# A two-layer latent mixer on 8 cores: two weight splits, one pair of modulation rows and two stacks are given other places in the order

## The chip, the cores and the metric

The kernel runs as one program on the 8 NeuronCores of a Trainium2 chip. Each core computes 128 of the 1024 latent tokens and needs nothing from the others: it reads a window of tokens around its own and recomputes what it shares with its neighbours. The time is that of one execution on the device, in microseconds (us), and the slowest core counts.

## The reference, cut to what matters

Two layers work on a latent stream (1024 tokens, 1024 channels) and on 256 context tokens. In each layer, for a stream `x` with its condition `c`:

```python
shift, scale, gate = split(silu(c) @ w_mod[l] + b_mod[l], 3)
h = rms_norm(x, norm_w[l]) * (1 + scale) + shift
B, C, u, z_a, q, k, v, z_b, g_a, g_b = split(h @ w_in[l])
y_a = (B * conv3(C * u)) * silu(z_a)                  # 512 channels
y_b = attention(rope(q), rope(k), v, sink) * silu(z_b)  # 8 heads, 2 key heads
m = sigmoid(g_a) * (y_a @ w_a_out) + sigmoid(g_b) * (y_b @ w_b_out)
x = x + gate * (m @ w_o)
```

Latent queries read the keys of their own block of 128 tokens, of the block on either side, and all 256 context keys. After layer 1 only the latent stream is left, through a last RMSNorm.

## The kernel before, in words

**Tiling.** Channels lie on the 128 partitions, tokens on the free axis. Every weight is cut into tiles of 128x1024 float32 (512 KB); a tile is loaded by one DMA on SyncE's queue into a numbered slot of SBUF and is used once. A tile of layer 0 is then split: ScalarE copies it, rounded, into a "high half" (line 849), and VectorE subtracts that from the tile for a "low half" (line 1147). TensorE multiplies both halves with activations that are split in the same way, three matmuls for each tile of 128 channels (lines 1527 to 1529). In layer 1 most tiles are multiplied unsplit in float32, against the core's own 128 tokens (line 1537); only v and k of layer 1, which need 384 latent and 256 context tokens, are split.

**One list sets the order.** `Plan.build` writes a list of items, and every engine walks through it in that order, each doing its own share of an item. What matters here:
- `slot`: one projection of a weight tile into a bank of PSUM. The banks are used in a ring of four, and TensorE may begin a slot only when the reader of the bank's last content (ScalarE or VectorE) has taken it.
- `row`: two tiles of `w_mod`, 32 small matmuls into columns of one bank, `pM` (line 1566). Four pairs make the group of layer 0's gates, six a group of layer 1. `modsum` (line 1579) adds a finished group up into other columns of the same bank, and `modv` on VectorE (line 1279) reads the sums there. A row that comes after a `modv` in the list waits for it (`modv_ready`).
- `stat` (line 1627 on TensorE, a square root on ScalarE at line 914), `rstd` (a reciprocal on VectorE, line 1153), `own` and `norm`: the RMSNorm of layer 1. `norm` makes, for a channel tile, a scaled copy on VectorE (line 1159), the high half of the activations on ScalarE (line 974) and the low half on VectorE (line 1180).
- q of layer 1 is copied from PSUM by ScalarE (line 888) and rotated by VectorE (lines 1110 to 1116). `stack` puts rotated keys or queries into the form of the score matmuls, high half on ScalarE (lines 867 to 881), low half on VectorE (lines 1129 to 1135); `scores` (line 1658) waits for them. `fill(n)` puts n slots of further projections into the list.

**The passage from layer 0 to layer 1** stands in the list in this order: the last slots of w_o, `stat` for the latent tokens, `modsum` and `modv` of layer 1, `rstd`, `own`, two more slots of w_o, `added` (the sum of squares of the context tokens, line 1171), then `norm` for the latent tokens in five pieces (1, 1, 2, 2, 2 channel tiles) with the four q slots between them and the second `stat` and a load of ScalarE's function table (line 924) after the second piece; then C, zb, U and Z of the convolution with four pieces of the context's `norm` between them; then v, k, B, v, k, the stacks and the turned v; then zb, C, U, Z again and the first `scores`.

**Where a split is done.** `Plan.number` gives each split tile the item after which ScalarE makes its high half (as soon as the last user of its place has ended) and the item after which VectorE makes its low half (the next slot or norm). For v of layer 1 these are the slot of w_o tile 5 for the context and that of tile 6; for k those of tile 6 and tile 7. Each load goes out in the order in which tiles are first touched, and a slot of SBUF is free again when a split tile's low half has been made or an unsplit tile has been multiplied.

**Where rows go.** `modulate(n)` adds to a credit at certain places of layer 0. Where it reaches 2, it puts the next pair of w_mod tiles into the list, and ahead of that the `modsum` of a group that is complete. The group of layer 0's gates is complete after the pair at the twelfth of the 20 attention steps; its `modsum` and `modv` stand two steps later, right ahead of the first row pair for layer 1.

Of the kernel before, what the change touches and what calls it, by code (L numbers as in the profile page):

```python
# [76 lines left out]
MID = 5  # L77


M_ORDER = [(d, n) for d in range(KT - 2) for n in range(2)] + [(d, n) for n in range(2) for d in (KT - 2, KT - 1)]  # L80


# [77 lines left out]
class Plan:  # L160
# [46 lines left out]
    def build(self):  # L207
        it = self.items
        due = []
        for layer in range(DEPTH):  # L210
# [6 lines left out]
            credit = [0]  # L217
# [8 lines left out]
            def fill(n):  # L226

                while n > 0 and (begun or todo):
                    if not begun:
                        kind, i = todo.pop(0)  # L230
                        begun.extend(self.tile(kind, layer, i))
                    slot = begun.pop(0)
                    if slot[1].kind == "Z" and not begun:
                        convolve()
                    it.append(slot)
                    if slot[1].kind == "U" and not begun:
                        conv.append(slot[1])
                    n -= 1 if slot[1].kind != "wa" or layer else 0.5

            def convolve():  # L240
                if conv:
                    it.append(("conv", conv.pop()))

            def modulate(n=1):

                credit[0] += n
                while firsts and credit[0] >= 2:
                    credit[0] -= 2
                    if due:
                        it.append(("modsum", due.pop()))  # L250
                        if it[-1][1].tiles()[-1].layer == 0:
                            it.append(("modv", 0, 2 * KT, 3 * KT))
                    at, i, size = firsts.pop(0)
                    pair = self.pair(at, i, i + 1, size)
                    it.append(("row", pair))
                    if len(pair.group.pairs) == size:
                        due.append(pair.group)

            def queries(pair):

                slots = self.tile("q", layer, pair)
                return slots, [("stack", slots[0][1], n) for n in range(len(slots))]

            if layer == 0:

                k, v = self.tile("k", 0, 0), self.tile("v", 0, 0)
                slots, stacks = queries(0)
                keys = k[0][1]
                early = [self.pair(0, j, KT + j) for j in range(KT)]

                def rows_at(j):
                    return [("row", early[j])] if j < KT else []

                def summed(j):
                    return [("modsum", early[j].group), ("modk", j), ("norm0", j)] if j < KT else []

                def first(kind, j):
                    return [("first", kind, j)]

                it += [("square", j) for j in range(KT)]  # L280
                it += [("stat", 0, 0), ("rstd", 0, 0), ("table",)] + rows_at(0) + [("spread",)] + summed(0)
                it += first("k", 0) + rows_at(1) + summed(1) + rows_at(2) + first("k", 1) + summed(2)
                it += first("v", 0) + first("v", 1) + rows_at(3) + first("k", 2) + summed(3) + first("v", 2)
                it += first("q", 0) + rows_at(4) + first("q", 1) + summed(4) + first("k", 3) + first("q", 2)
                it += first("v", 3) + rows_at(5) + first("q", 3)
                for j in range(4, KT):
                    it += summed(j + 1) + first("k", j)
                    it += first("v", j) + rows_at(j + 2) + first("q", j) if j < KT - 1 else first("q", j) + first("v", j)
                it += k + slots + v + [("stack", keys, 0)]
                fill(1)  # L290
                it.append(("stack", keys, 1))
                fill(1)
                it += [("stack", keys, 2), ("vturn", 0)] + stacks
                fill(3)
                modulate()
                blocks, n_fill = [1, 2, 3, CTX_BLK, CTX_BLK + 1], (2, 1)
            else:
                v, k = self.tile("v", 1, 0), self.tile("k", 1, 0)
                keys = k[0][1]
                qs = [queries(pair) for pair in range(3)]  # L300
                it += [("added", 0, 0), wo[KT - 3][1], ("stat", 1, 0)]
                while due:
                    it.append(("modsum", due.pop(0)))
                it += [("modv", 1, 0, 3 * KT), ("rstd", 1, 0), ("own",), wo[KT - 2][1]]
                qs.append(queries(3))
                it += [wo[KT - 1][1], ("added", 0, 1), ("norm", 1, 0, 0, 1)] + qs[0][0] + [("norm", 1, 0, 1, 2)]
                it += [("stat", 1, 1), ("table",)] + qs[1][0] + [("norm", 1, 0, 2, 4)] + qs[2][0]
                it += [("norm", 1, 0, 4, 6)] + qs[3][0] + [("norm", 1, 0, 6, 8), ("rstd", 1, 1)]
                for n in range(0, KT, 2):
                    fill(1)  # L310
                    it.append(("norm", 1, 1, n, n + 2))
                it += [v[0], k[0]]
                fill(1)
                it += [v[1], ("stack", keys, 0), k[1], ("vturn", 1)]
                fill(2)
                it.append(("stack", keys, 1))
                it += qs[0][1]
                fill(2)
                blocks, n_fill = [2], (4, 3)
            for pair in range(PAIRS):  # L320
                for block in blocks:
                    st = self.step(layer, pair, block)
                    it.append(("scores", st))
                    stacks = []
                    if layer and pair + 1 < PAIRS:
                        stacks = qs[pair + 1][1]
                    if layer == 0 and block == blocks[-1] and pair + 1 < PAIRS:
                        fill(len(begun))
                        slots, stacks = queries(pair + 1)
                        it += slots  # L330
                    else:
                        fill(n_fill[0])
                    it += [("turn", st)] + stacks
                    if conv:
                        convolve()
                    elif layer == 0 and not stacks:
                        modulate(1)
                    fill(n_fill[1])
                    it.append(("av", st))
                    if layer == 0 and stacks:  # L340
                        fill(1)
            while begun or todo:
                fill(1)
                modulate()
            if layer == 0:
                it.append(("ysplit", 0))
            for i in range(KT // 2):
# [4 lines left out]
                if i == KT // 2 - 1 and layer == 0:  # L352
                    split = [("msplit", d, n) for d, n in M_ORDER]
                    it += split[:6] + [wb[0]] + split[6:10] + [wb[2]] + split[10:13] + [wb[1]] + split[13:14]
# [15 lines left out]
    def number(self):  # L370
# [6 lines left out]
        for n, item in enumerate(self.items):  # L377
# [24 lines left out]
            if item[0] == "slot":  # L402
                t, part = item[1], item[1].parts[item[2]]
# [33 lines left out]
        for t in self.split:  # L437
            if t.u < len(placed):
                after, low = placed[t.u]
            else:  # L440
                after = self.split[t.ws_before()].ends
                low = next(n for n in range(after + 1, len(self.items)) if self.items[n][0] in ("slot", "norm"))
            self.low_after.setdefault(low, []).append(t)
            self.split_after.setdefault(after, []).append(t)
            t.begins = after
# [67 lines left out]
def build(nc, plan, xs_in, xo_in, vec_in, cos_in, sin_in, mask_in, wt, out):  # L513
    stack = ExitStack()
    with stack:
# [151 lines left out]
        def m_before(layer, d, n):  # L667
            return M_ORDER.index((d, n)) if layer == 0 else 2 * KT + d

# [1064 lines left out]
def build_program(plan, shapes):  # L1734
    nc = bass.Bass("TRN2", target_bir_lowering=False)
    ins = [nc.dram_tensor(n, shapes[n], F32, kind="ExternalInput").ap() for n in _INS]
    out = nc.dram_tensor("out", (P, KT, BLK), F32, kind="ExternalOutput").ap()
    build(nc, plan, *ins, out)
    return nc
# [48 lines left out]
```

## Time and profile before

| | |
|---|---|
| time, median of 2 runs | 734.9 us (722.94 and 746.86) |
| the profiled execution's own time | 721.98 us |
| its span on the slowest core (6) | 720.2 us |
| spans of the other cores | 702.0 to 720.0 us |
| TensorE busy, core 6 | 681.5 us, 95% of the span |
| VectorE busy | 382.6 us, 53% |
| ScalarE busy | 262.6 us, 36% |
| chain that ended last | 83% TensorE, 6% VectorE, 3% ScalarE |

Busy time is the share of the span in which an engine worked on at least one instruction. The table says that TensorE has work nearly always; what can be had without less work is the 5% in which it hasn't, and the time that its clock takes from it. The time of an execution is 1.8 us more than the span of its slowest core.

### The profile page before, as it was taken

How to read it: one execution, taken by the hardware profiler on the slowest of the kernel's cores; microseconds unless marked ns; L12 is line 12 of the kernel's file. 1: busy time of each engine (PE TensorE's matmuls, PEld its weight loads, DVE VectorE, ACT ScalarE, POOL GpSimd, SP SyncE). 2: the span in 40 equal slices, each digit the busy share in tenths (PEclk: the TensorE clock that was granted, in tenths of full speed). 3: DMA queues.
4: the chain of work that ended last, by engine and by line, in shares of the span. 5: the costliest groups of instructions: out<-in, count | busy, mean ns of one | idle time of the engine just before them, and what ended most of it. 6: DMA issues, size and time to landing. Idle time of an engine off the chain costs nothing.

```text
span 720.2 us, 15271 instructions; the slowest of 8 cores (702.0 to 720.2 us)
## 1 busy us (share of the span) xinstructions
PE 681.5 (95%) x5338; PEld 658.5 (91%) x5338; DVE 382.6 (53%) x856; ACT 262.6 (36%) x583; POOL 1.7 (0%) x11
## 2 busy tenths in 40 slices
PE   3599999999999999999999999999998999999995
PEld 2488998999999999899999999998998999999995
DVE  0366976577566676466554343426337765544212
ACT  4454833434434434243433311243214443223022
POOL 0000000000000000000000000000000000000000
PEclk9799999999999999999999999999999888888887
DMA  8975130311313113322224975352452537555640
GB/s 231 339 225 175 44 102 34 118 60 59 117 61 117 60 59 118 117 59 61 88 93 130 307 233 163 112 137 60 137 159 76 158 106 230 186 176 188 211 137 29
DMA packets 26617, 94.91 MB, mean 132 GB/s; under 512 B 2864, under 2 KB 4528, under 8 KB 26416
## 3 DMA queue, kind: packets, MB, share of 16 engines
q1 hardware_dynamic: 26400, 91.32, 41.3%
q10 hardware_dynamic: 144, 2.63, 1.1%
q8 instruction: 45, 0.74, 0.4%
q14 instruction: 28, 0.23, 0.1%
HBM read 93.41 MB, written 0.52 MB: 130 GB/s over the span
## 4 chain that ended last, share of the span: by engine, by line
PE 83%; DVE 6%; issue 4%; ACT 3%; DMA 2%; SPq 1%; DVEq 0%; ACTq 0%
PE pp L1527 18%; PE pp L1529 17%; PE pp L1528 17%; PE pp L1537 14%; PE pS L1672 3%; PE pM L1566 2%; DMA mid<-wt 2%; PE pS L1658 2%; PE pS L1659 2%; PE pp L1683 2%; PE pp L1684 2%; PE pS L1566 1%; DVE hf L1159 1%; PE pp L1618 1%; PE pp L1613 1%
## 5 line engine op out<-in xcount | busy, mean ns | idle before, releaser
L1527 PE MATMUL pp<-hS,ws 128*128 128x256 f32 (+2 forms) x768 | 241.0, 314 | 3.1 <-DVE hS L1180 1.5
L1529 PE MATMUL pp<-hS,ws 128*128 128x256 f32 (+2 forms) x768 | 238.3, 310 | 0.0
L1528 PE MATMUL pp<-hS,ws 128*128 128x256 f32 (+2 forms) x768 | 237.8, 310 | 0.0
L1527 PEld LDWEIGHTS pp<-hS,ws 128*128 128x128 f32 x768 | 145.4, 189 | 6.9 <-issue 6.9
L1528 PEld LDWEIGHTS pp<-hS,ws 128*128 128x128 f32 x768 | 145.9, 190 | 0.0
L1529 PEld LDWEIGHTS pp<-hS,ws 128*128 128x128 f32 x768 | 145.8, 190 | 0.0
L1147 DVE TENSOR_TENSOR ws<-raw,ws 128x1024 fp32r<-128x1024 f32 x48 | 58.6, 1220 | 11.7 <-ACT ws L849 11.5
L849 ACT ACTIVATE ws<-raw 128x1024 fp32r<-128x1024 f32 x48 | 50.6, 1055 | 31.9 <-PE pp L1529 31.7
L1018 ACT ACTIVATE tg<-pp 128x384 f32<-128x384 f32 (+2 forms) x48 | 18.5, 385 | 104.8 <-PE pp L1529 73.0
L1445 DVE TENSOR_TENSOR pt<-pS,pt 128x512 fp32r<-128x512 f32 (+1 forms) x56 | 31.4, 608 | 22.1 <-ACT pt L1072 22.1
L1527 PE MATMUL pp<-yS,ws 128*128 128x256 f32 (+1 forms) x128 | 40.8, 319 | 0.0
L1528 PE MATMUL pp<-yS,ws 128*128 128x256 f32 (+1 forms) x128 | 40.3, 315 | 0.0
L1529 PE MATMUL pp<-yS,ws 128*128 128x256 f32 (+1 forms) x128 | 40.3, 315 | 0.0
L1537 PE MATMUL pp<-h_own,more 128*128 128x128 f32 (+1 forms) x288 | 40.2, 308 | 0.0
L1537 PEld LDWEIGHTS pp<-h_own,more 128*128 128x128 f32 x288 | 39.3, 223 | 0.0
L1537 PE MATMUL pp<-h_own,raw 128*128 128x128 f32 (+1 forms) x272 | 38.7, 309 | 0.0
L1537 PEld LDWEIGHTS pp<-h_own,raw 128*128 128x128 f32 x272 | 37.7, 222 | 0.2
L1059 ACT ACTIVATE sinkexp<-sinkin 128x2 f32<-128x2 f32 x24 | 4.9, 203 | 84.1 <-DVE sinkin L1428 84.1
L1374 DVE SCALAR_TENSOR_TENSOR tg<-tg,pp 128x384 f32<-128x384 f32 (+2 forms) x24 | 10.1, 420 | 43.7 <-PE pp L1529 24.6
L1062 ACT ACTIVATE prob<-pS,negm 128x640 f32<-128x640 f32 (+1 forms) x48 | 32.5, 682 | 0.3
L1419 DVE TENSOR_REDUCE mx<-pS 128x2 f32<-128x1280 f32 (+1 forms) x24 | 29.3, 1219 | 5.7 <-PE pS L1659 5.6
L1658 PE MATMUL pS<-kS,q_st 128*128 128x384 f32 (+3 forms) x92 | 29.6, 340 | 0.6 <-DVE q_st L1135 0.6
(204 smaller groups left out, 1034.2 us busy)
## 6 DMA issues: line engine op xcount, KB each, us to landing
raw<-wt SPq DMA_DIRECT2D x100, 512.0 KB, 4.4
mid<-wt SPq DMA_DIRECT2D x35, 512.0 KB, 7.1
more<-wt SPq DMA_DIRECT2D x27, 512.0 KB, 4.7
xs<-xs_in SPq DMA_DIRECT2D x4, 642.0 KB, 9.4
x<-xs_in ACTq DMA_DIRECT2D x1, 2568.0 KB, 16.9
early<-wt SPq DMA_DIRECT2D x2, 512.0 KB, 19.8
xo<-xo_in SPq DMA_DIRECT2D x4, 254.0 KB, 10.2
out<-h_own SPq DMA_DIRECT2D x2, 256.0 KB, 2.9
```

The lines of the kernel that those rows point to most:

```text
L849: act.activation(halves(t, 0), raw_tile(t), ACT.Copy).then_inc(w_hi, 1)
L1062: act.activation(prob[:, h, 0:st.W], pS[:, h * st.W:(h + 1) * st.W], ACT.Exp, bias=negm[:, b, h:h + 1], scale=SCALE, accum_out=rsum[:, b, ...
L1147: dve.tensor_tensor(halves(t, 1), raw_tile(t), halves(t, 0).bitcast(F32), ALU.subtract)\
L1419: dve.tensor_reduce(mx[:, b, :], pS[:, 0:2 * st.W].rearrange("p (h w) -> p h w", h=2), AX.X, ALU.max).then_inc(mx_ready, 1)
L1445: dve.tensor_tensor(pt[:, 1, cols], pS[:, cols], pt[:, 0, cols].bitcast(F32), ALU.subtract).then_inc(pt_lo, 1)
L1527: pe.matmul(o, hi, a[:, 0, k, c], start=first, stop=False)
L1528: pe.matmul(o, hi, a[:, 1, k, c], start=False, stop=False)
L1529: last = pe.matmul(o, lo, a[:, 0, k, c], start=False, stop=end)
L1537: last = pe.matmul(o, raw_tile(t)[:, at:at + P], a, start=first, stop=end)
L1566: last = pe.matmul(rows_of(group)[g * ROWS:(g + 1) * ROWS], silu_p[:, k, at:at + ROWS], raw_tile(t)[:, k * P:(k + 1) * P], start=(k < GROU ...
L1658: pe.matmul(o, q, kS[:, 0, g, key:key + n], start=True, stop=False)
L1672: last = pe.transpose(pS[:, at:at + BLK], prob[:, h, t * BLK:(t + 1) * BLK], ident[:])
```

## The change

Three edits of the order; no instruction is added or left out.

```diff
+KV_SPLIT = {"v": ((0, 1), (4, 6)), "k": ((1, 2), (6, 8))}
...
                 while firsts and credit[0] >= 2:
-                    credit[0] -= 2
                     if due:
                         it.append(("modsum", due.pop()))
                         if it[-1][1].tiles()[-1].layer == 0:
                             it.append(("modv", 0, 2 * KT, 3 * KT))
+                            return
+                    credit[0] -= 2
                     at, i, size = firsts.pop(0)
                     pair = self.pair(at, i, i + 1, size)
                     it.append(("row", pair))
...
                 it += [v[1], ("stack", keys, 0), k[1], ("vturn", 1)]
-                fill(2)
+                fill(1)
                 it.append(("stack", keys, 1))
                 it += qs[0][1]
-                fill(2)
+                fill(3)
...
                 after = self.split[t.ws_before()].ends
-                low = next(n for n in range(after + 1, len(self.items)) if self.items[n][0] in ("slot", "norm"))
+                if t.layer:
+                    after, low = (self.items.index(("norm", 1, 0) + blocks) for blocks in KV_SPLIT[t.kind])
+                else:
+                    low = next(n for n in range(after + 1, len(self.items)) if self.items[n][0] == "slot")
```

- **Rows.** After the `modsum` and `modv` of layer 0's gates, `modulate` returns without a row and keeps its credit. The row pair for tiles 0 and 1 of layer 1 goes to the next place, after the turn of the second attention step further on.
- **Halves.** ScalarE makes the high half of v after the first piece of layer 1's latent `norm` and that of k after the second; VectorE makes the low half of v after the fourth piece and that of k after the fifth. Both tiles are first touched later, so their loads and the slots that the tiles behind them get are other ones.
- **Stacks.** The stacks of the context's keys and of the first queries stand behind one slot of fill (zb) rather than two (zb and C). The number of slots ahead of the first `scores` of layer 1 is four in both.

## Rows read from the trace of the kernel before

**Rows 1.** Spans and mean granted TensorE clock of three cores.
```profile
core 3: 702.0 us, clock 0.987
core 6: 720.2 us, clock 0.945
core 7: 720.0 us, clock 0.944
```

**Rows 2.** Stretches, core 6: start:end, length, busy PE, PEld, DVE, ACT, POOL, PEclk, DMA, GB/s.
```profile
300.00:304.60 4.60, 4.60 (x44) 4.40 (x37) 0.00 (x0) 0.00 (x0) 0.00 (x0) 0.63 0.71 240
...
320.00:482.00 162.00, 162.00 (x1321) 158.21 (x1321) 68.31 (x134) 48.26 (x93) 0.00 (x0) 1.00 0.51 150
...
556.00:560.00 4.00, 4.00 (x23) 3.94 (x23) 2.25 (x8) 1.41 (x4) 0.00 (x0) 0.64 0.80 218
...
602.00:660.00 58.00, 58.00 (x433) 56.78 (x433) 28.70 (x81) 15.40 (x45) 0.00 (x0) 0.81 0.58 182
```

**Rows 3.** The first of these stretches on core 7, same columns.
```profile
300.00:304.60 4.60, 3.37 (x46) 3.20 (x47) 1.01 (x4) 0.04 (x1) 0.00 (x0) 1.00 0.41 125
```

**Rows 4.** TensorE in order of time: start us, us, operation [idle before <-releaser].
```profile
299.84 1.08 PE L1566 MATMUL pM<-raw,silu_p 128*32 128x128 f32 x32 [1.76 <-DVE modv L1279]
```

**Rows 5.** VectorE in order of time, around the sums of layer 0's gates.
```profile
298.75 0.69 DVE L1445 TENSOR_TENSOR pt<-pS,pt 128x512 fp32r<-128x512 f32 x1 [0.46 <-ACT pt L1072]
299.36 0.23 DVE L1279 SCALAR_TENSOR_TENSOR modv<-pM,vec 128x8 f32<-128x8 f32 x2
```

**Rows 6.** Loads of weight tiles: issues, KB each, median us to landing.
```profile
raw<-wt SPq DMA_DIRECT2D x100, 512.0 KB, 4.4
```

**Rows 7.** VectorE, a low half of w_a; from the chain, the second turn behind.
```profile
319.41 1.23 DVE L1147 TENSOR_TENSOR ws<-raw,ws 128x1024 fp32r<-128x1024 f32 x1
...
330.94 1.09 PE pS L1672 x10
```

**Rows 8.** TensorE in order of time, from the last slots of layer 0.
```profile
555.83 0.67 PE L1627 MATMUL pS<-acc,ones 128*128 128x256 f32 x2 [3.01 <-DVE acc L1171]
...
573.03 0.46 PE L1527 MATMUL pp<-hS,ws 128*128 128x384 f32 x1 [1.47 <-DVE hS L1180]
...
584.60 0.40 PE L1527 MATMUL pp<-hS,ws 128*128 128x256 f32 x1
...
601.10 0.46 PE L1658 MATMUL pS<-kS,q_st 128*128 128x384 f32 x1 [0.63 <-DVE q_st L1135]
```

**Rows 9.** ScalarE in order of time, the same stretch.
```profile
545.02 1.05 ACT L849 ACTIVATE ws<-mid 128x1024 fp32r<-128x1024 f32 x1
545.97 0.56 ACT L914 ACTIVATE acc<-pS,eps 128x384 f32<-128x384 f32 x1
...
553.92 0.42 ACT L1031 ACTIVATE tg<-x 128x256 f32<-128x256 f32 x1 [0.46 <-DVE x L1389]
...
556.72 0.26 ACT L888 ACTIVATE q_raw<-pp 128x128 f32<-128x128 f32 x1
...
572.52 0.26 ACT L991 ACTIVATE cb<-pp 128x130 f32<-128x130 f32 x1
...
594.22 0.28 ACT L1000 ACTIVATE th<-pp 128x128 f32<-128x128 f32 x1 [1.26 <-PE pp L1537]
...
596.72 1.69 ACT L867 ACTIVATE kS<-k_raw 64x256 fp32r<-64x256 f32 x4
```

**Rows 10.** VectorE in order of time, the same stretch.
```profile
554.01 1.22 DVE L1147 TENSOR_TENSOR ws<-raw,ws 128x1024 fp32r<-128x1024 f32 x1
555.15 0.42 DVE L1171 TENSOR_TENSOR acc<-acc,tg 128x256 f32<-128x256 f32 x1
...
557.45 0.28 DVE L1110 TENSOR_TENSOR q_out<-q_raw,cos_s 128x128 f32<-128x128 f32 x1
...
562.04 0.29 DVE L1110 TENSOR_TENSOR q_out<-q_raw,cos_s 128x128 f32<-128x128 f32 x1 [1.33 <-ACT q_raw L888]
...
583.95 0.29 DVE L1343 SCALAR_TENSOR_TENSOR th<-th,pp 128x128 f32<-128x128 f32 x1 [0.18 <-DVE cv L1214]
```

## The prediction, made before the changed kernel was run

> **What bounds the kernel now.** I read the spans and clocks of the cores first, then the page's busy times, TensorE's timeline wherever it was idle, and the timelines of the engines that it waited for. TensorE has work in 95% of the span, so an edit of the order can gain only what TensorE waits, and what its clock loses behind a wait. The change touches two places where it waits. One is the sum of layer 0's gates: 1.76 us until VectorE has read the sums [rows 4]. The other is the passage to layer 1, with three waits on core 6: 3.01 us ahead of the second `stat`, 1.47 us ahead of v, 0.63 us ahead of the first scores [rows 8]. Together 6.87 us, 1.0% of the span. From there to the end TensorE runs without waits that matter, so what it gains or loses before the scores arrives at the end.
>
> The clock is the other part of the reading. All of layer 0 runs at a granted clock of 1.00; in layer 1 core 6 has 0.81, between the two levels of 1.2 and 2.4 GHz [rows 2]. Core 3, whose mean is 0.987, ends at 702.0 us; core 6, at 0.945, at 720.2 [rows 1]. No edit changes the work behind this, so I carry it over and let the range hold it.
>
> **Rows edit.** Today the row pair waits for `modv_ready`. VectorE comes to `modv` only after the low part of a turn that ends at 299.44 [rows 5]. After the change TensorE goes from `modsum` straight to w_a's next slot, which goes to another bank that was read long before; the next thing it needs from VectorE is that same turn's low part, 24 matmuls later. The row pair itself, 1.08 us, is paid as before, two steps further on, where `modv` is long past. Its two loads now reuse slots that low halves of ga and wa free. The later of these ends at 319.41 + 1.23 = 320.6 [rows 7]; with 4.4 us to land [rows 6] the tile is there at 325.0, six us ahead of the turn at 330.94 behind which the row now stands [rows 7]. That is the cover; without it the wait would come back there. So the edit is worth the wait, **-1.76 us**.
>
> Behind that wait, core 6 shows a clock of 0.63 for 4.6 us, which is 4.6 x 0.37 = 1.70 us more [rows 2]; core 7 has 1.00 behind the same wait [rows 3]. The Trainium skill (TensorE: Matmul & The Clock Gate, "HAM oscillation — how this bites in real kernels") says that a wait between matmuls can send the clock to its low level, so that the next work starts slow and the gap is paid twice. By that rule core 6's gain here would be 3.46 us rather than 1.76. The trace agrees on core 6 and not on core 7, and core 7 ends 0.2 us before core 6 [rows 1], so the slowest core gains 1.76. That is what I take.
>
> **Halves edit, what it gives.** Ahead of the square root of the first `stat`, ScalarE makes v's high half; without it the root starts at 545.02, not 545.97 [rows 9]: 0.95 us, passed on by the reciprocal, `own` and all that VectorE does next. Each low half holds VectorE for 1.14 us (from 554.01 to the next start, 555.15 [rows 10]). The one of v goes whole: 1.14. Without that of k, the last `added` would start once its square is there, 553.92 + 0.42 + 0.1 = 554.44, not 555.15 [rows 9, 10]: 0.71. Sum 2.80: the wait for `stat` falls from 3.01 to about 0.2, and the norms start 2.80 us sooner.
>
> **Halves edit, what it takes back.** The norms are a chain between VectorE and ScalarE, and the rotations of q stand in VectorE's queue between them.
> - v's high half now stands in ScalarE's queue ahead of the copy of the first q: 1.05 less 0.08 of overlap = 0.97. That copy ends at 556.98 and VectorE takes it at 557.45 [rows 9, 10]; of those 0.47 us a handover needs 0.09, so 0.38 hides and 0.59 is paid.
> - k's high half stands ahead of the second square root, the table load and the copy of the second q. VectorE already waits 1.33 us for that copy [rows 10], so all 0.97 is paid.
> - v's low half stands in VectorE's queue ahead of the last rotation and the last two norms: 1.14.
>
> Together 2.70. What waits for the end of this chain is v's first slot: it needs the bank of C, which ScalarE copies behind the last norm, at 572.52 [rows 9]. (The profile puts the 1.47 us down to VectorE; by the list it is this copy, which ends 0.25 us before v starts.) It now comes 0.10 us sooner. The wait in front of `stat` has moved to here.
>
> Then k's low half, another 1.14 behind the last latent norm, delays the context's norms and the convolution by 1.14 - 0.10 = 1.04. The second slot of v needs the bank of Z, which VectorE reads at 583.95 for 0.29 us; with 0.26 for the handover to TensorE (the `added` ends at 555.57, `stat` starts at 555.83 [rows 8, 10]) that slot would start at 585.54, not at 584.60 [rows 8]: **+0.94 us**. Loads: the tile of the second C waits for k's low half, about 574.4, and with 4.4 us to land [rows 6] is there at 579, before v's second slot; those of U, Z and B behind it on SyncE's queue have the time of v, k and the stacks. Z and B of the first tile take slots that w_o frees near 550, and come sooner. I put the loads at nothing.
>
> **Stacks edit.** The stack of the context's keys starts behind zb's tanh, which ends at 594.50, rather than at 596.72 [rows 9]: 2.2 us sooner, more than the 0.63 us that the scores wait [rows 8]. Four slots stand ahead of them either way, so this wait goes: **-0.63 us**; late next is TensorE itself. C's copy, now behind the stack, frees a bank that is wanted only after the scores.
>
> **Sum.** -1.76 + 0.94 - 0.63 = -1.45 us on the slowest core. Against the profiled execution: core 7's 720.0 - 1.45 + 1.78 (721.98 less the span of 720.2) = **720.3 us**. That execution lies 0.96 us under the lower of the two runs shown and 12.9 under their median, which is the middle between 722.94 and 746.86; I forecast against its like. Bounds: the rows edit lies between 0 (the wait comes back elsewhere) and -3.46; the other two between -5.11 (all three waits go) and 4.22 - 2.80 + 1.70 = +3.1 (all four pieces paid, and a spell of low clock as in [rows 2]). I take the middle because the chain is readable step by step. That makes 713.4 to 725.1.
>
> **Rivals.**
> - *The halves fit into gaps* (chance 0.12). ScalarE is idle around the norms' pieces, and if q's copies and rotations had more slack than I read, the 2.80 us would stay. Then 1.47 and 0.63 go as well: 721.98 - 0.2 - 1.76 - 5.11 = about 715. Against it: VectorE's 1.33 us wait for the very copy behind which k's high half now stands [rows 10].
> - *The clock answers the longer wait* (chance 0.13; the other side). TensorE now reaches v some three us early and stands there, as it stood ahead of `stat`; behind that wait core 6 had 0.64 for four us [rows 2], but there the next stop hid it. Behind v and k little hides it. One spell costs 1.70, one more behind the wait for Z's bank as much again: 720.3 + 3.4 = 723.7. It decides once more than the 1.45 gained is paid, that is with the first spell that nothing absorbs.
> - *The clock of layer 1 stays at 1.00* (0.10). All cores end as core 3 did: 702 to 703.
> - *The lower clock comes earlier* (0.15), as in a run of 746.86: 24.9 us more at 0.81 is some 106 us of earlier start (24.9 / 0.235). Then about 745, or 733 as the middle with a run of the first kind.
> - The rest, 0.50, is the forecast: 718 to 723.
>
> **Numbers.** Only clock cases leave 713 to 725. The range of 702 to 736 takes in the third rival and a median that mixes the fourth with the forecast, and leaves out some 0.1 to 0.2. A measurement of this kernel tells about 2% from no change, and 1.45 us is 0.2%. Faster by over 2%: the third rival, and a median set against 734.9, 0.19. Slower by over 2%: the fourth where it falls on the changed kernel alone, 0.09. Within: 0.72.
>
> **What would show it.** Right: no wait between `modsum` and w_a's slot; a wait ahead of the second `stat` under 0.5 us; waits ahead of zb, U, Z and v that add up to four to six us; the start of v within 0.3 us of 573 less what the rows edit saved; the second slot of v about 0.9 us late against it; no wait ahead of the scores. Wrong: a row pair that waits for its tile; v's start some two us or more sooner; a clock near 0.6 behind the wait for v; a wait for a tile of layer 1.

## The result, and the profile after

The changed kernel takes **704.97 us** in the median of 11 executions, the kernel before 723.04 in the median of 10 beside it; the ratio is 0.9728, 95% interval 0.9712 to 0.9743. 720.3 was forecast, with a range of 702 to 736. Cores leave the full clock in neighbouring pairs (0-1, 2-3, 4-5, 6-7): a pair that has left it ends near 719 us, one that hasn't near 701. The ratio sets the executions of the changed kernel in which no pair left it against the kernel before, in each of whose executions here one did (721.79 us and more), and the counts of pairs below leave out the 10 executions over 740 us, in which pairs are low for longer. "8 of 56 pairs fell" means 14 executions with 4 pairs each; so many fell in the changed kernel here, in the 11 executions of the median and three more.

The profiled execution took 702.69 us. Spans and mean granted clocks of three cores:

```profile
core 2: 700.9 us, clock 0.985
core 3: 700.7 us, clock 0.981
...
core 6: 700.1 us, clock 0.981
```

From the page, TensorE's busy time and the clock in 40 slices of the span (tenths of full speed):

```profile
PE 660.7 (94%) x5338; PEld 636.4 (91%) x5338; DVE 382.4 (55%) x856; ACT 262.2 (37%) x583; POOL 1.7 (0%) x11
...
PEclk9879999999999999999999999999999999999998
```

Core 6 ended at 720.2 us with a clock of 0.945 [rows 1], and now at 700.1 with 0.981. TensorE has the same matmuls and is busy for 660.7 us, 20.8 less than the 681.5 of before; the clock never stays low. So most of the gain of 18 us is clock; what the order of the work is worth beside it is measured below, at about 2 us. For the order, TensorE's timeline on core 2, which has no spell of low clock in this execution (start us, us, operation, idle before and releaser):

```profile
300.13 0.29 PE L1584 MATMUL pM<-vec,rows_s 128*128 128x16 f32 x2
300.27 0.42 PE L1532 MATMUL pp<-yS,ws 128*128 128x384 f32 x1
...
329.82 1.08 PE L1571 MATMUL pM<-raw,silu_p 128*32 128x128 f32 x32
...
542.68 0.81 PE L1632 MATMUL pS<-acc,ones 128*128 128x384 f32 x2
...
552.13 0.67 PE L1632 MATMUL pS<-acc,ones 128*128 128x256 f32 x2 [0.94 <-DVE acc L1176]
...
563.43 2.03 PE L1542 MATMUL pp<-h_own,mid 128*128 128x130 f32 x16 [1.32 <-ACT q_raw L893]
567.18 2.02 PE L1542 MATMUL pp<-h_own,more 128*128 128x128 f32 x16 [1.72 <-ACT q_raw L893]
572.16 0.41 PE L1532 MATMUL pp<-hS,ws 128*128 128x384 f32 x1 [2.96 <-DVE hS L1185]
...
577.86 0.41 PE L1532 MATMUL pp<-hS,ws 128*128 128x384 f32 x1 [1.24 <-DVE szb L1348]
...
584.76 0.36 PE L1532 MATMUL pp<-hS,ws 128*128 128x256 f32 x1 [0.68 <-DVE th L1348]
...
598.16 0.42 PE L1663 MATMUL pS<-kS,q_st 128*128 128x384 f32 x1
```

The like of it in the kernel before is core 3, which with core 2 kept its clock there:

```profile
543.97 0.81 PE L1627 MATMUL pS<-acc,ones 128*128 128x384 f32 x2
...
556.13 0.67 PE L1627 MATMUL pS<-acc,ones 128*128 128x256 f32 x2 [3.01 <-DVE acc L1171]
...
569.48 2.02 PE L1537 MATMUL pp<-h_own,mid 128*128 128x128 f32 x16 [1.72 <-ACT q_raw L888]
573.33 0.41 PE L1527 MATMUL pp<-hS,ws 128*128 128x384 f32 x1 [1.83 <-DVE hS L1180]
...
584.80 0.35 PE L1527 MATMUL pp<-hS,ws 128*128 128x256 f32 x1 [0.66 <-DVE th L1343]
...
599.77 0.41 PE L1658 MATMUL pS<-kS,q_st 128*128 128x384 f32 x1 [1.32 <-DVE q_st L1135]
```

Cores start at slightly different times, so I count from the first `stat` (542.68 after, 543.97 before). The wait ahead of the second `stat` fell from 3.01 to 0.94; what was saved is waited again ahead of U, Z and v (1.32, 1.72, 2.96). v starts 29.48 us behind the first `stat`, before 29.36. The scores start at 55.48, before 55.80. Where the clock left full speed in the kernel before, and what went on there, is seen in stretches of 2 us on core 6 (start:end, length, busy PE, PEld, DVE, ACT, POOL, granted clock, DMA share, GB/s):

```profile
558.00:560.00 2.00, 2.00 (x11) 2.00 (x11) 1.11 (x3) 0.63 (x2) 0.00 (x0) 0.50 0.84 225
560.00:562.00 2.00, 2.00 (x18) 2.00 (x18) 0.62 (x1) 1.91 (x3) 0.00 (x0) 0.87 0.98 246
562.00:564.00 2.00, 2.00 (x21) 2.00 (x20) 1.75 (x7) 0.03 (x1) 0.00 (x0) 1.00 1.03 322
564.00:566.00 2.00, 2.00 (x20) 2.00 (x19) 1.72 (x6) 1.28 (x3) 0.00 (x0) 1.00 0.92 299
566.00:568.00 2.00, 2.00 (x18) 2.00 (x17) 1.79 (x6) 0.28 (x1) 0.00 (x0) 0.84 0.20 80
568.00:570.00 2.00, 2.00 (x16) 1.95 (x16) 1.72 (x6) 1.03 (x3) 0.00 (x0) 0.81 0.79 236
```

There are two different low clocks here. One is a spell at 0.50 (1.2 GHz), which comes behind the 3.01 us wait and is over at 561. The other comes at 566: TensorE is busy without a gap, and the clock goes from 1.00 to 0.81 and stays there until the end. From 554 to 566 the core loads at 200 to 320 GB/s: SyncE's queue, which issues the loads in order, is held until the low halves of v and k are made, and then the tiles behind them go out in one burst. I call the second one **the fall**. It costs core 6 150.2 us from 570 to its end where core 3 needs 132.0.

### The profile page after: what moved, and what is told of

It reads as the page before. It is cut to its first block, busy times and chain, and to the rows that moved or that the text cites. A ratio compares the mean times of both kernels' runs of the same rounds, so it can differ in the third digit from the quotient of the medians.

```text
span 700.9 us, 15271 instructions; the slowest of 8 cores (699.8 to 700.9 us)
## 1 busy us (share of the span) xinstructions
PE 660.7 (94%) x5338; PEld 636.4 (91%) x5338; DVE 382.4 (55%) x856; ACT 262.2 (37%) x583; POOL 1.7 (0%) x11
## 4 chain that ended last, share of the span: by engine, by line
PE 80%; DVE 8%; issue 4%; ACT 3%; DMA 2%; SPq 1%; DVEq 1%; ACTq 0%
PE pp L1532 18%; PE pp L1534 17%; PE pp L1533 17%; PE pp L1542 10%; PE pS L1677 3%; PE pM L1571 2%; PE pS L1663 2%; DMA xo<-xo_in 2%; PE pS L1664 2%; PE pp L1688 2%; PE pp L1689 2%; DVE hf L1164 1%; PE pp L1618 1%; PE pS L1571 1%; PE pp L1623 1%
## 5 line engine op out<-in xcount | busy, mean ns | idle before, releaser
L1532 PE MATMUL pp<-yS,ws 128*128 128x256 f32 (+1 forms) x128 | 40.2, 314 | 0.0
L1534 PE MATMUL pp<-yS,ws 128*128 128x256 f32 (+1 forms) x128 | 39.6, 310 | 0.0
L1533 PE MATMUL pp<-yS,ws 128*128 128x256 f32 (+1 forms) x128 | 39.6, 309 | 0.0
L1542 PE MATMUL pp<-h_own,more 128*128 128x128 f32 (+1 forms) x320 | 37.6, 275 | 1.7 <-ACT q_raw L893 1.7
L1542 PEld LDWEIGHTS pp<-h_own,more 128*128 128x128 f32 x320 | 36.7, 192 | 1.9 <-issue 1.9
L1542 PE MATMUL pp<-h_own,raw 128*128 128x128 f32 (+1 forms) x256 | 30.1, 275 | 0.1
L1542 PEld LDWEIGHTS pp<-h_own,raw 128*128 128x128 f32 x256 | 29.4, 191 | 0.4 <-issue 0.3
L1077 ACT ACTIVATE pt<-pS 128x512 fp32r<-128x512 f32 (+1 forms) x56 | 26.4, 535 | 8.2 <-PE pS L1677 8.1
```

What stands on the lines that cost most here:

```text
L1077: act.activation(pt[:, 0, cols], pS[:, cols], ACT.Copy).then_inc(pt_hi, 1)
L1532: pe.matmul(o, hi, a[:, 0, k, c], start=first, stop=False)
L1533: pe.matmul(o, hi, a[:, 1, k, c], start=False, stop=False)
L1534: last = pe.matmul(o, lo, a[:, 0, k, c], start=False, stop=end)
L1542: last = pe.matmul(o, raw_tile(t)[:, at:at + P], a, start=first, stop=end)
```

## Experiments

The runs took place on four chips, and each run is held against the kernel before on its own chip. On the chip of the first four runs 32 of 36 pairs of the kernel before fell.

**Which edit keeps the clock.** Rows and stacks without the halves, and the halves alone:

```diff
 # rows and stacks: the kernel before with
+                            return
...
-                fill(2)
+                fill(1)
...
-                fill(2)
+                fill(3)
 # halves: the kernel before with
+                if t.layer:
+                    after, low = (self.items.index(("norm", 1, 0) + blocks) for blocks in KV_SPLIT[t.kind])
...
```

> The changed kernel with the halves of v and k where they were before: the rows edit and the stacks edit alone. Theory A (the halves edit keeps TensorE's clock up in layer 1, by what it does to the waits of the passage): most cores fall to 0.81 near 566 again and the time is that of before less the wait at the sums and the one at the scores: 721.98 - 1.8 - 0.6 = about 719.6, 0.3% faster. Theory B (the rows edit does it, or the chip was in another state when the changed kernel ran): clocks of 0.98 to 1.00 and 702 to 705 us, as with the full change.

> The halves edit alone on the kernel before. Theory A: clocks as in the changed kernel, most cores at 0.98 to 1.00; the fast executions 702.7 + 1.8 (the wait at the sums stays) + some 1 (the scores wait) = 705 to 706 us, 2.3% faster than before. Theory B: the clock falls as before and the time is within 1 us of before's 722, by my chain even 0.3 to 0.9 us slower.

Rows and stacks: 720.51 us, ratio 0.9959 (0.9937 to 0.998), 22 of 24 pairs fell. Halves alone: 706.78, ratio 0.9777 (0.9754 to 0.9799), none of 16. So the clock is kept by the halves edit. In the run of the halves all eight cores have a spell at 0.50 behind the 2.97 us wait ahead of v, and full clock behind it; core 6:

```profile
576.00:578.00 2.00, 2.00 (x8) 2.00 (x7) 1.83 (x3) 0.10 (x1) 0.00 (x0) 0.50 0.29 16
578.00:580.00 2.00, 2.00 (x12) 2.00 (x11) 1.69 (x6) 0.97 (x3) 0.00 (x0) 0.89 0.73 201
580.00:582.00 2.00, 2.00 (x14) 2.00 (x13) 1.41 (x5) 0.91 (x2) 0.00 (x0) 1.00 1.02 322
```

**The wait put back, and the split taken out.** In the changed kernel, operations of the halves' size stand in for them in their old places, on data that nobody needs; in the kernel before, the halves of v and k of layer 1 are made for 8 of 1024 columns only.

```diff
 # stand-ins: the changed kernel with
+                if n == plan.find("wo", 0, 5).ends:
+                    act.activation(m[:, 0:2, 0:512], m[:, 0:2, 0:512], ACT.Copy)
...
+                    dve.tensor_tensor(m[:, d:d + 2, 0:512], m[:, d:d + 2, 0:512], m[:, 6:8, 0:512], ALU.subtract)
 # short halves: the kernel before with
+                c = slice(0, 8 if t.layer else KT * P)
```

> The changed kernel, with a copy on ScalarE and two subtractions on VectorE of the size of the moved halves, on data that is dead by then, in the places that the halves of v and k had before. They bring back the 3 us wait ahead of the second stat, and keep the waits ahead of zb, U, Z and v that the halves edit makes; the norms come 2.8 us later. Theory A1 (the clock falls because TensorE, back from the 3 us wait, runs to v without a wait; the waits that the halves edit spreads hold it up): clocks stay at 0.98 to 1.00, time 702.7 + 2.8 = 705.5 us. Theory A2 (the 3 us wait, with the spell of low clock that follows it, is what brings the fall to 0.81): most cores fall again, 720 to 723 us.

> The kernel before with the halves of v and k of layer 1 made for 8 of 1024 columns only (the rest is left over from earlier tiles, so k and v of layer 1 are wrong): the price of the halves by itself. The wait ahead of the second stat shrinks from 3.0 to some 0.2 us and the chain of norms starts 2.8 us sooner with nothing given back, so TensorE runs from q to v with hardly a wait. Theory A1 (a run without waits brings the fall): the clock falls on most cores, about 721.98 - 4 = 718 us. Theory A2 (the 3 us wait brings it): no fall, 702 + 1.8 + 0.6 - 1.8 = about 702 to 704 us.

Stand-ins: 723.14 us, 4 of 12 pairs fell. Short halves: 702.55, ratio 0.9718 (0.9696 to 0.974), none of 12. In the second the wait ahead of `stat` is 1.47 us and there is no spell. In the first the wait is 3.01 again, yet the fall isn't where it was: it comes at 582 to 583, in the burst of loads that the changed order sends out behind v. Ahead of v this run also has the wait of 2.97 us that the changed order makes. Core 0 of it, TensorE at v and the stretches behind:

```profile
574.29 0.66 PE L1537 MATMUL pp<-hS,ws 128*128 128x384 f32 x1 [2.97 <-DVE hS L1190]
...
576.00:578.00 2.00, 2.00 (x10) 2.00 (x10) 1.83 (x3) 0.00 (x0) 0.00 (x0) 0.71 0.59 164
578.00:580.00 2.00, 2.00 (x13) 1.74 (x11) 1.69 (x6) 1.07 (x3) 0.00 (x0) 1.00 1.06 356
580.00:582.00 2.00, 2.00 (x12) 2.00 (x12) 1.69 (x6) 0.91 (x2) 0.00 (x0) 1.00 1.06 227
582.00:584.00 2.00, 2.00 (x13) 2.00 (x12) 1.69 (x6) 1.07 (x3) 0.00 (x0) 0.86 0.89 283
584.00:586.00 2.00, 2.00 (x16) 2.00 (x15) 1.09 (x5) 0.00 (x0) 0.00 (x0) 0.81 0.10 35
```

Behind the wait of 3.01 us loads end here by 558 and come again from 576 on, and no core falls in between; so that wait alone doesn't decide it, and the falls follow the later wait and its loads.

**The waits filled with idle matmuls, a wait in layer 0.** Twelve matmuls of the identity with itself go into the 3.01 us wait of the kernel before, and into the wait ahead of v in the changed one; a wait of 3.43 us, which ends near 515, is put into layer 0 of the changed kernel.

```diff
+                    pe.matmul(pS[:, 2 * BANK:2 * BANK + P], ident[:], ident[:], start=True, stop=True)
...
 # wait in layer 0: three copies on ScalarE, and ahead of w_o's tile 3
+                            pe.wait_ge(held, 3)
```

> The kernel before, with 12 matmuls of the identity with itself (128 columns, float32, some 0.22 us each, 2.7 us together, into a bank that nothing reads) in TensorE's queue between the first q slot and the second stat, where it waits 3.01 us. Halves, norms and loads stay where they were. Theory A2 (the wait, with the spell of low clock behind it, brings the fall to 0.81): nearly no pair of cores falls, 702 + 1.8 = 704 us, 2.5% faster, by a change that saves no work and no wait. Theory A3 (it is the place of the halves, the timing of the norms or of the loads): 31 of 36 pairs of cores fell in the executions of the kernel before, and as many do here, 722 us.

> The changed kernel with the same 12 matmuls ahead of v's first slot, where the wait now is (2.97 us). In the changed kernel 8 of 56 pairs of cores ended near 719 us rather than 700. Theory A2: these come from the spells of low clock behind the wait for v, and go with it: no pair falls, 702 to 703 us in all executions. If fillers themselves cost or the rest of the waits suffices, 1 in 7 pairs still falls.

> The changed kernel with a wait of about 3 us put into layer 0: TensorE stands ahead of w_o's fourth tile until ScalarE has made three copies of dead data behind the third. Theory A2a (such a wait brings the fall wherever it is): pairs of cores fall to 0.81 some 10 us behind it, near 530, 700 + 3 + 1.7 + 0.23 x 165 = about 740 us on them. Theory A2b (it takes the layer 1 work behind it, unsplit float32 matmuls): no more falls than without, 702.7 + 3.1 + up to 1.7 for the spell of low clock = 706 to 707.5 us.

This chip hardly falls: 1 of 100 pairs of the kernel before, 0 of 40 and 0 of 32 with the fillers, 1 of 36 with the wait. So these runs say nothing of the fall, and whether a wait in layer 0 can bring it stays open. They say something else: with the clock equal, the kernel before takes 706.35 us and the changed one with its fillers 704.28, ratio 0.9965 (0.9953 to 0.9977). That is what the order is worth, 2.07 us, if the fillers themselves cost nothing: in the kernel before they change nothing (0.9994, 0.9985 to 1.0004). The wait in layer 0 takes the changed kernel to 708.77 us, 4.5 more than the 704.28 with fillers: the 3.43 us of the wait, and a spell of low clock behind it (0.57 for four us on core 2).

The changed kernel itself and both kernels with idle matmuls once more, on a chip that falls (18 of 24 pairs of the kernel before, 722.69 us):

> The changed kernel once more, on the chip of the next two. In the last three runs the kernel before ended at 706 us with hardly a fallen pair of cores, on a chip where the clock of layer 1 holds; with the first four it ended at 723, as at the first timing. On a chip of the first kind the change gives what the waits give: 706.4 - 2.0 (1.76 + 0.28 as on core 3 of the kernel before) = 704.4 us, 0.3% faster, same. On a chip of the second kind 704 to 705 in its undisturbed executions, 2.7% faster.

> The kernel before with 12 idle matmuls in the 3.01 us wait, again, for a chip where the kernel before falls to 0.81. Theory A2 (the wait and the spell of low clock behind it bring the fall): on a chip where the kernel before takes 722 us, nearly no pair falls and it takes 705 to 706. Theory A3 (the place of the halves, the timing of norms or loads): 722, as before. On a chip where the kernel before takes 706: 706, nothing told apart.

> The changed kernel with the 12 idle matmuls ahead of v, again, beside the changed kernel. Theory A2: on a chip of the second kind no pair of cores falls, where 8 of 56 did in the changed kernel, so all undisturbed executions are at 702 to 704. On a chip of the first kind: within 0.5 us of the changed kernel; a spell of low clock behind v costs less than the waits that follow hide.

The changed kernel: 703.56 us, 1 of 16. The kernel before with the idle matmuls: 722.51, 10 of 20. The changed kernel with them: 703.19, none of 16, all executions within 702.69 and 704.04; that is the best complete version I ran, though 0 of 16 against 1 of 16 doesn't tell the two apart. The run in the middle brings down the theory that the spell at 0.50 causes the fall. Its core 4 has no spell, and falls, with its idle time ahead of `stat` down to 0.34 us:

```profile
560.00:562.00 2.00, 2.00 (x20) 2.00 (x19) 0.62 (x1) 1.98 (x3) 0.00 (x0) 1.00 1.00 289
562.00:564.00 2.00, 2.00 (x20) 2.00 (x20) 1.30 (x6) 0.38 (x2) 0.00 (x0) 1.00 1.06 283
564.00:566.00 2.00, 2.00 (x18) 1.95 (x18) 1.72 (x4) 1.31 (x3) 0.00 (x0) 0.92 0.92 305
566.00:568.00 2.00, 2.00 (x17) 2.00 (x16) 1.79 (x8) 0.00 (x0) 0.00 (x0) 0.81 0.60 211
```

**Loads or wait.** The last two runs set the remaining candidates against each other. One keeps the wait and moves the loads, the other keeps the loads and gives TensorE real work in the wait:

```diff
 # late loads: the kernel before with
+                if t is plan.find("zb", 1, 1):
+                    sp.wait_ge(hl_ready, norm_before(1, 0, KT - 1) + 1)
...
-            free[t.slot] = t.begins if t.split else t.ends
+            free[t.slot] = 332 if t.layer and t.split else t.begins if t.split else t.ends
 # real work: the kernel before with, ten times ahead of the second stat
+                    pe.matmul(pS[:, 2 * BANK:2 * BANK + P], raw_tile(t)[:, at:at + P], h_own[:, n % KT, 1:1 + BLK],
+                              start=True, stop=True)
```

> The kernel before, all instructions in their old places, but with the weight loads around the 3.01 us wait moved: the tiles of Z and B of layer 1 get the slots that w_o frees near 550 us and so load during the wait, as in the changed kernel, and the second zb and all tiles behind it are held on SyncE's queue until the last latent norm, near 570 us. Between about 556 and 569 us, where the kernel before loads at 200 to 320 GB/s, the profile should show no load at all; the wait ahead of the second square sum stays at 3.0 us, and the spell of low clock behind it as well. Theory L (the fall to 0.81 needs the burst of loads beside dense matmuls): the fall of pairs of cores near 565 us is gone or rare, and the kernel ends at 702 to 706 us on a chip where the kernel before ends near 723. Theory W (it needs TensorE to stand still for 3 us and come back at full work on all cores): pairs of cores fall as often as in the kernel before, with the fall at 563 to 567 us, and the time is 720 to 723. If the loads matter only in part, some of the pairs fall, fewer than in the kernel before.

> The kernel before with ten more matmuls in the 3.01 us wait ahead of the second square sum; other than in the run with idle identity matmuls, these multiply a real weight tile (that of the second q) with the normed activations, whose result goes to a bank that nobody reads. All loads are where they were. The wait should fall to under 0.6 us, and no spell of low clock should follow. Theory W (TensorE standing still and coming back): with TensorE at real work through the wait, the fall to 0.81 near 565 us is gone or rare, and the time is 702 to 706 us on a chip where the kernel before ends near 723. Theory L (the loads beside dense matmuls): pairs of cores fall as often as in the kernel before, 720 to 723 us. If neither the wait nor the loads alone is the cause, both kernels of this call keep the fall; if each is needed, both lose it.

In all 9 executions of the kernel before on this chip pairs fell, 21 of 36 in all; it takes 722.52 us. With the loads moved: 705.83, ratio 0.9764 (0.9745 to 0.9783), 1 of 20 pairs. With real work in the wait: 705.96, ratio 0.9768 (0.9749 to 0.9788), none of 20. Each theory expected one of the two to keep falling; neither did. Late loads, core 6: the wait is the old 3.01 us, the spell is there, no load from 556 to 572, and no fall. The burst comes after that, beside v, behind a wait of only 1.83 us.

```profile
555.32 0.67 PE L1629 MATMUL pS<-acc,ones 128*128 128x256 f32 x2 [3.01 <-DVE acc L1173]
...
556.00:558.00 2.00, 2.00 (x12) 2.00 (x12) 1.39 (x6) 0.46 (x2) 0.00 (x0) 0.51 0.04 8
558.00:560.00 2.00, 2.00 (x13) 2.00 (x13) 1.19 (x3) 1.13 (x3) 0.00 (x0) 0.63 0.00 0
...
562.00:564.00 2.00, 2.00 (x20) 2.00 (x19) 1.68 (x5) 0.54 (x2) 0.00 (x0) 1.00 0.00 0
...
576.00:578.00 2.00, 2.00 (x12) 2.00 (x11) 1.71 (x5) 0.59 (x3) 0.00 (x0) 0.87 0.98 379
```

Real work, core 6: the wait is 0.78 us, the burst is there at up to 404 GB/s beside a TensorE without a gap, and no fall.

```profile
555.04 0.67 PE L1638 MATMUL pS<-acc,ones 128*128 128x256 f32 x2 [0.78 <-DVE acc L1171]
...
556.00:558.00 2.00, 2.00 (x20) 2.00 (x19) 1.66 (x7) 0.19 (x2) 0.00 (x0) 1.00 0.84 311
558.00:560.00 2.00, 2.00 (x20) 2.00 (x19) 1.10 (x2) 1.40 (x3) 0.00 (x0) 1.00 1.03 404
560.00:562.00 2.00, 2.00 (x20) 2.00 (x19) 0.64 (x4) 1.14 (x2) 0.00 (x0) 1.00 1.04 358
562.00:564.00 2.00, 2.00 (x20) 2.00 (x19) 1.61 (x5) 0.82 (x2) 0.00 (x0) 1.00 0.68 213
```

So the fall near 565 needs both: TensorE without real work for three us (standing still, or with identity matmuls), and then full work beside a burst of loads. Either taken away, the fall is gone but for 1 pair in 40. The short halves agree: the burst is there, the wait only 1.47 us, none of 12. The changed kernel takes both from the place at 565: its wait ahead of `stat` is 0.94 us, and the loads of that time, now let out sooner, are over by 558.

Both are needed, but they aren't enough. The changed kernel has a like of the pair later, 2.97 us ahead of v and a burst from 574 on. With the stand-ins pairs fell at that very place (both that fell in the profiled execution; 4 of 12 in all), with the halves alone, with the same wait and burst, none did (of 16), in the changed kernel few (8 of 56, and 1 of 16 where the kernel before had 18 of 24). What makes the difference no run settles, and no trace shows any of the nine falls of the changed kernel.

## Why the prediction was near on the order and wrong on the clock

**The step that failed** is the sentence on the clock: "No edit changes the work behind this, so I carry it over". The work behind is unchanged, but the fall isn't set there; it is set between 554 and 566 us, in the passage that the halves edit rewrites; core 6 of the changed kernel kept 0.981 and ended at 700.1 us, where 0.945 and some 719 were carried over. The stretches of [rows 2], 556 to 560 and 602 to 660, lie on either side of the fall and don't show it. (Nor is "all of layer 0" at 1.00: core 6 has 0.63 from 300 to 304.6 in the same rows.) Core 3 runs the same list of instructions as core 6 and didn't fall [rows 1], which I read as a state of the chip rather than as a point in time at which something tips. What came is the third rival, the clock of layer 1 at 1.00 with 702 to 703 us, to which I gave a chance of 0.10. The time lies in the range for that rival's sake alone, and the median with some luck: in 5 of its 11 executions a pair fell (720.62 to 721.25 us), and with a sixth it would have been near 720.

**The rows edit** went as told: no wait between `modsum` at 300.13 and the slot at 300.27, and the row pair at 329.82 has none either. The 1.76 us wait is gone.

**What the halves edit gives**: 2.80 forecast, 2.53 measured, from the starts of the reciprocal and of the first `norm` on VectorE. Core 3 of before, then core 2 of after:

```profile
546.94 2.56 DVE L1153 RECIPROCAL acc<-acc 128x384 f32<-128x384 f32 x1 [1.15 <-ACT acc L914]
...
555.80 0.61 DVE L1159 SCALAR_TENSOR_TENSOR hf<-x,mod_a,acc 128x384 f32<-128x384 f32 x1
```

```profile
544.72 2.56 DVE L1158 RECIPROCAL acc<-acc 128x384 f32<-128x384 f32 x1 [0.21 <-ACT acc L919]
...
551.98 0.62 DVE L1164 SCALAR_TENSOR_TENSOR hf<-x,mod_a,acc 128x384 f32<-128x384 f32 x1
```

From the first `stat` the reciprocal starts 2.04 us later rather than 2.97 (0.93, forecast 0.95), the norm 9.30 rather than 11.83. The wait ahead of `stat` was forecast at 0.2 and is 0.94, because TensorE comes there sooner too: the first q slot takes its tokens from `own`, which moved with the reciprocal. It ends 8.51 us behind the first `stat` (552.13 - 0.94 - 542.68), before 9.15 (556.13 - 3.01 - 543.97).

**What it takes back**: 2.70 forecast; 2.53 gained and v 0.12 later is 2.65. The waits ahead of U, Z and v on core 2 sum to 6.00 us, and core 6 has 0.15 more ahead of zb; four to six were forecast. v's second slot was forecast 0.94 late and is 1.25 late (42.08 against 40.83 behind the first `stat`). I had named the bank of Z; the profile shows a wait of 1.24 ahead of k as well, for the bank of zb, which VectorE reads behind k's low half. That term was 0.31 too small.

**The stacks edit**: the scores don't wait. With the clock at 1.00 the wait that goes is 1.32 (core 3), not the 0.63 of core 6; I take it that core 6's slower TensorE hid the rest. So on a core at full clock the sum is -1.76 and 55.48 - 55.80 = -0.32, together -2.08 us, where -1.45 was forecast for core 6; where clocks were equal, 2.07 was measured.

**The other rivals.** The halves didn't fit into gaps. The clock does answer the wait ahead of v on cores 1, 3 and 6, as the second rival says; core 6:

```profile
570.00:572.00 2.00, 0.70 (x2) 0.73 (x3) 1.72 (x4) 2.00 (x4) 0.00 (x0) 0.68 0.00 0
572.00:574.00 2.00, 2.00 (x8) 2.00 (x7) 2.00 (x2) 0.01 (x1) 0.00 (x0) 0.50 0.28 39
574.00:576.00 2.00, 2.00 (x13) 2.00 (x13) 1.52 (x4) 0.84 (x3) 0.00 (x0) 0.97 0.68 211
```

which the prediction had put among the signs against it. But it isn't paid: all eight cores end between 699.8 and 700.9, those without a spell among them, since the waits ahead of k and of v's second slot take it up. The fourth rival's price was wrong too. I divided by 0.235, as if 0.81 made every matmul longer by 1/0.81; the 150.2 us against 132.0 from 570 on say 1.138, and from the first scores on, where fewer waits dilute it, 119.1 (720.2 - 601.10) against 102.2 (702.0 - 599.77) say 1.165. So 24.9 us would by estimate be some 150 to 180 us of earlier fall (24.9 / 0.165 and 24.9 / 0.138), not 106.

## What to carry to other kernels

When one core of a profile ends well ahead of the rest with the same instructions, find the stretch of a few us in which the others lose the clock, before anything is called carried over: an edit that touches that stretch can be worth far more than its own waits (of 18 us here, 2 were the waits). A wait of some us on TensorE right ahead of a held-back burst of loads was such a place here; moving the loads away from behind the wait, shortening the wait, or filling it with real work each kept the clock. And take the median of a kernel with such a tipping point by its parts: the slowest of four pairs counts, so 8 of 56 pairs were enough to bring about half the executions to 720 us.

## What the runs showed of the hardware

- The fall to 0.81 takes pairs of neighbouring cores. In the kernel before with identity matmuls cores 4 and 5 ended at 720.1 us and cores 6 and 7 at 703.3 and 700.7. The Trainium skill (TensorE: Matmul & The Clock Gate, Seeing it yourself) describes a peak-current limiter that takes a whole die to 13/16 of the clock. The level agrees with the 0.81 measured; "the whole die" doesn't agree with these four cores.
- Dense matmuls on all eight cores didn't bring the fall by themselves: from 320 to 540 us, in layer 0 of the kernel before, TensorE of each core was busy for 219 of 220 us at 1.00.
- It differs by chip: of the kernel before, 32 of 36 pairs fell on one, 18 of 24, 21 of 36, and 1 of 100 on a fourth. The runs on one chip lie close together in time, so chip and hour aren't told apart.
- A clock of 0.81 cost 13.8% of the time from 570 us on and 16.5% from the first scores on (the sums above), not the 23% of 1/0.81.
- Identity matmuls kept the spell at 0.50 away, but not the fall: 10 of 20 pairs; a real weight tile and the normed tokens in their place, on another chip, 0 of 20. The Trainium skill (same page and section) says that the limiter depends on the data; these two runs agree with that, but don't prove it, as the chips differ.
